# Expert token lists scattered to memory in the routing loop, and read back item by item, in a hybrid attention and mixture-of-experts layer

**Profiler page.** One profiled execution on the slowest core, in us unless ns is written; L12 is line 12 of the kernel. 1 busy time (PEld: TensorE's weight loads), 2 busy tenths in 40 slices (PEclk: granted clock), 3 DMA queues, 4 the chain that ended last, 5 costly groups with the idle time before them and its releaser, 6 DMA issues. The chain is left out here.

```text
span 2540.9 us, 39687 instructions
## 1 busy us (share of the span) xinstructions
PE 2284.9 (90%) x12695; PEld 1590.8 (63%) x12696; DVE 1870.1 (74%) x3378; ACT 1397.3 (55%) x1764; POOL 356.4 (14%) x254
## 2 busy tenths in 40 slices
PE   6996888888888967999999999999999999999993
PEld 4665555455555854677666667677677666667662
DVE  3334666677876666889887778899889887778883
ACT  3331444465654124676765656767677665557662
POOL 1110000000002201112121112121212212111211
PEclk9998999899998978999999999999999999999996
DMA  3001000000003524889878778889888777877974
GB/s 137 25 17 40 6 5 5 17 1 1 1 1 107 214 90 155 301 345 339 307 268 301 281 254 323 329 296 365 304 321 328 296 283 258 294 257 291 335 282 161
DMA packets 109749, 504.27 MB, mean 198 GB/s; under 512 B 12035, under 2 KB 21438, under 8 KB 75902
## 3 DMA queue, kind: packets, MB, share of 16 engines
q1 hardware_dynamic: 91358, 451.26, 46.4%
q0 software_dynamic: 16032, 43.92, 7.3%
q10 hardware_dynamic: 2304, 8.39, 0.8%
HBM read 467.22 MB, written 36.31 MB: 198 GB/s over the span
## 5 line engine op out<-in xcount | busy, mean ns | idle before, releaser
L1994 DVE TENSOR_TENSOR e_lo<-raw,e_hi 128x2048 fp32r<-128x2048 f32 x396 | 903.5, 2288 | 222.9 <-ACT e_hi L1915 221.7
L1915 ACT CAST e_hi<-raw 128x2048 fp32r<-128x2048 f32 x396 | 753.9, 1908 | 291.5 <-PE e_pU L1791 139.6
L1784 PE MATMUL e_pU<-e_hi,e_xhi 128*128 128x512 f32 x1056 | 314.3, 420 | 0.5 <-issue 0.4
L1784 PE MATMUL e_pU<-e_hi,e_xlo 128*128 128x512 f32 x1056 | 288.5, 395 | 0.0
L1791 PE MATMUL e_pU<-e_lo,e_xhi 128*128 128x512 f32 x1056 | 285.0, 392 | 0.0
L1784 PEld LDWEIGHTS e_pU<-e_hi,e_xhi 128*128 128x128 f32 x1056 | 186.5, 191 | 113.4 <-issue 65.0
L1784 PEld LDWEIGHTS e_pU<-e_hi,e_xlo 128*128 128x128 f32 x1056 | 202.0, 191 | 45.8
L1791 PEld LDWEIGHTS e_pU<-e_lo,e_xhi 128*128 128x128 f32 x1056 | 200.1, 189 | 43.2
L1727 POOL DMA_INDIRECT acc<-e_y,e_idx x33 | 62.5, 1894 | 913.9 <-ACT e_y L1938 913.9
L1784 PE MATMUL e_pD<-e_hi,e_hhi 128*128 128x512 f32 x528 | 159.0, 423 | 1.5 <-DVE e_hlo L2000 1.5
L1784 PE MATMUL e_pD<-e_hi,e_hlo 128*128 128x512 f32 x528 | 143.4, 393 | 0.0
(11 more groups left out here) (378 smaller groups left out, 3724.0 us busy)
## 6 DMA issues: line engine op xcount, KB each, us to landing
raw<-in_moe_w SPq DMA_DIRECT2D x396, 1024.0 KB, 7.8
x_t<-in_x SPq DMA_DIRECT2D x8, 512.0 KB, 3.4
raw<-in_w_out SPq DMA_DIRECT2D x8, 512.0 KB, 5.8
r_x<-in_x SPq DMA_DIRECT2D x8, 512.0 KB, 4.7
acc<-r_h ACTq DMA_DIRECT2D x8, 512.0 KB, 5.3
hn<-r_hn ACTq DMA_DIRECT2D x8, 512.0 KB, 4.4
f_h<-acc SPq DMA_DIRECT2D x8, 512.0 KB, 8.1
out<-f_o SPq DMA_DIRECT2D x8, 512.0 KB, 4.2
```

The costliest lines, as they stand in the source:

```text
L1784: last = T.matmul(bank(out, b), a[:, k, :], hi[sl][:, c0 + 512 * b:c0 + 512 * b + 512], start=first and a is a_hi and (k, c0) == steps[0], ...
L1915: nc.scalar.copy(hi[sl][:], raw[r][:]).then_inc(hi_ready, 1)
L1994: V.tensor_tensor(lo[sl][:], raw[r][:], hi[sl][:].bitcast(F32), ALU.subtract).then_inc(lo_ready, 1)
```

**Timings so far.**

| | before |
|---|---|
| time, median of 3 (lowest to highest) | 2552.51 us (2546.48 to 2555.53) |
| the profiled execution's own time | 2542.66 us |
| its span | 2540.9 us, mean granted clock 0.960 |
| TensorE busy (PE) | 2284.9 us, 90% |
| VectorE busy (DVE) | 1870.1 us, 74% |
| ScalarE busy (ACT) | 1397.3 us, 55% |
| GpSimd busy (POOL) | 356.4 us, 14% |
| scatters of results with row numbers e_idx | x33, 33 items |

**Reference program.**

```python
def moe_ffn(h, router_w, router_b, w1, b1, w2, b2):      # N = 1024 tokens, 32 experts, TOP_K = 4
    logits = (xt @ router_w + router_b)
    top_val, top_idx = lax.top_k(logits, TOP_K)
    gate = jax.nn.softmax(top_val, axis=-1)
    # for every expert e: tok = the tokens that chose it, g = their gates
    hcat = xt[tok] @ w1[e] + b1[e]                        # 1024 -> 2048
    a = jnp.minimum(hcat[:, :D_FF], SWIGLU_LIMIT)
    up = jnp.clip(hcat[:, D_FF:], -SWIGLU_LIMIT, SWIGLU_LIMIT)
    glu = a * jax.nn.sigmoid(SWIGLU_ALPHA * a)
    y = (((up + 1.0) * glu) @ w2[e] + b2[e]) * g[:, None] # 1024 -> 1024
    # out[tok] += y
```

**Modification.** In the routing loop each tile is now counted as it is done (`count`, `places`), and GpSimd scatters the tile's token numbers, four per token, into a list in DRAM with SPAN = 1120 entries for each expert; unused entries keep the number of a dump row. The gates are stored in DRAM behind each quarter row of the normed x. In `experts`, `pick`, `prepare` and `addresses` are gone. GpSimd loads the token numbers of an item from the list with five small DMAs (`load_idx`), VectorE derives the row numbers from them (`keep_idx`), GpSimd gathers the wider rows, and VectorE copies the gates out of the gathered rows (`keep_gates`).

```diff
+SPAN = CAP * (MORE + 1)
+WITH_GATES = QUARTER + NE
@@ route, SyncE @@
+            sp.wait_ge(gated, 1)
+            of_gates = R["hn"][0:SEQ].rearrange("(t p) (j c) -> p t j c", p=P, j=GROUPS)
+            for j in range(GROUPS):
+                sp.dma_start(of_gates[:, :, j, QUARTER:], lg[:]).then_inc(gates_out, 16)
+            sp.wait_ge(gates_out, 16 * GROUPS)
@@ route, GpSimd @@
+            def scatter(t):
+                pool.wait_ge(placed, t + 1)
+                for k in range(TOPK):
+                    pool.indirect_dma_start(R["list"], bass.IndirectOffsetOnAxis(at_i[:, t, k:k + 1], 0), tok[:, t, :], None
+                                            ).then_inc(listed, 16)
...
+            pool.wait_ge(listed, 16 * TOPK * NT)
@@ route, TensorE @@
+            def count(t):
+                hold(pe, took_r, t + 1, passed)
+                nc.tensor.matmul(pP[:], C["before"][:], took_b[:], start=True, stop=True)
+                nc.tensor.matmul(pC[:], C["ones_b"][:], took_b[:], start=True, stop=True).then_inc(posd, 1)
-            pe.wait_ge(took_r, 1)
-            for j in range(NT):
-                nc.tensor.matmul(pC[:], C["ones_b"][:], took_b[:, j, :], start=(j == 0), stop=(j == NT - 1))
...
@@ route, VectorE @@
+            def places(t, S):
+                hold(dve, posd, t + 1, passed)
+                S.mark(V.tensor_tensor(at[:], pP[:], base[:], ALU.add))
+                S.wait(dve)
+                S.mark(V.tensor_tensor(at_k[:], hot[:], B(at[:].unsqueeze(1), [P, TOPK, NE]), ALU.mult))
+                S.mark(V.tensor_tensor(base[:], pC[:], base[:], ALU.add))
+                S.wait(dve)
+                S.mark(V.tensor_reduce(at_f[:], at_k[:], AX_X, ALU.add))
+                hold(dve, S.sem, S.base + S.n, passed)
+                V.tensor_copy(at_i[:, bass.ds(t, 1), :], at_f[:].unsqueeze(1)).then_inc(placed, 1)
@@ experts, GpSimd @@
-            def gather(i):
-                hold(pool, idx_ready, i + 1, passed)
+            def load_idx(at):
+                pool.dma_start(idx_next[:, 0:1], R["list"][bass.ds(at, P), :]).then_inc(idx_in, 16)
+                for j in range(GROUPS):
+                    pool.dma_start(rest_row[REST * j:REST * j + REST], R["list"][P:, :][bass.ds(at, REST), :]
+                                   ).then_inc(idx_in, 16)
+            def idx_free(i):
+                for b in range(2):
+                    pool.wait_ge(gathered[b], 16 * i)
+                hold(pool, idx_kept, i, passed)
+            def gather(i, turned):
+                if turned is not None:
+                    hold(pool, filled, turned, passed)
+                    hold(pool, gate_read, i, passed)
+                hold(pool, idx_kept, i + 1, passed)
                 pool.indirect_dma_start(x0[:], None, R["hn"], bass.IndirectOffsetOnAxis(idx_next[:, 0:1], 0)
                                         ).then_inc(gathered[0], 16)
...
-            gather(0)
-            gather(1)
+            load_idx(0)
+            gather(0, None)
+            idx_free(1)
+            load_idx(SPAN)
+            gather(1, 3)
             with pool.Fori(1, last) as n:
-                gather(n + 1)
+                idx_free(n + 1)
+                load_idx(pool.value_load(one(W.tab[0:1, bass.ds(n + 1, 1), 3:4]), min_val=0, max_val=NE * SPAN - CAP))
+                gather(n + 1, fill_x(n) + 3)
                 scatter(n - 1)
@@ experts, TensorE @@
                 def between_up(p):
-                    if p == 0:
-                        pick(n + 1, fill_pick(n))
@@ experts, VectorE @@
-            def prepare(i, ts):
...
-            def addresses(i, S, f):
...
+            def keep_idx(i):
+                hold(dve, idx_in, IDX * i + IDX, passed)
+                V.scalar_tensor_tensor(idx_next[:, 1:2], rest_row[:], float(GROUPS), W.group[:], ALU.mult, ALU.add)
+                V.tensor_copy(rows[:, bass.ds(i, 1), 0:1], idx_next[:, 0:1].unsqueeze(1))
+                V.scalar_tensor_tensor(rows[:, bass.ds(i, 1), 1:2], rest_row[:].unsqueeze(1), float(GROUPS),
+                                       W.group[:].unsqueeze(1), ALU.mult, ALU.add).then_inc(idx_kept, 1)
+            def keep_gates(i):
+                e = expert(dve, i)
+                for b, x in enumerate((x0, x1)):
+                    hold(dve, gathered[b], 16 * i + 16, passed)
+                    last = V.tensor_copy(gates[:, bass.ds(i, 1), b:b + 1],
+                                         x[:, QUARTER:WITH_GATES][:, bass.ds(e, 1)].unsqueeze(1))
+                last.then_inc(gate_read, 1)
@@ in the loop over items, behind part p @@
                     if p == 1:
+                        keep_idx(n + 1)
                         dve.wait_ge(sg_ready, n)
                         S.mark(V.tensor_tensor(sg[:], g[:], sg[:], ALU.mult))
...
-                    if p == 4:
-                        addresses(n + 1, S, fill_pick(n))
+                    if p == 9:
+                        keep_gates(n + 1)
...
-                    if p == 6:
-                        prepare(n + 2, range(0, NT // 2))
-                    if p == 8:
-                        prepare(n + 2, range(NT // 2, NT))
```

More of the change, by code:

```diff
@@ L1248, in route @@
         hnT = M.sb("r_hnT", [P, KT, P])
+        base, at, at_k = M.sb("r_base", [P, NE]), M.sb("r_at", [P, NE]), M.sb("r_atk", [P, TOPK, NE])
+        at_f, at_i = M.sb("r_atf", [P, TOPK]), M.sb("r_ati", [P, NT, TOPK], I32)
+        tok_f, tok = M.sb("r_tokf", [P, NT]), M.sb("r_tok", [P, NT, 1], I32)
+        spare = M.sb("r_spare", [P, CAP], I32)
+        over, row = M.sb("r_over", [P, GROUPS]), M.sb("r_row", [P, 1])
         lg_t, top_t, top_i = M.sb("r_lgt", [P, NE]), M.sb("r_top", [P, 8]), M.sb("r_topi", [P, 8], U32)
@@ L1262, in route @@
         pL = M.ps("r_pL", [P, NE])
-        pP, pC = M.ps("r_pP", [P, NT, NE]), M.ps("r_pC", [P, NE])
+        pP, pC = M.ps("r_pP", [P, NE]), M.ps("r_pC", [P, NE])
         s = lambda x: M.sem("r_" + x)
@@ L1269, in route @@
         zero, z_out, own, e_in, e_out, took_r, posd = s("z"), s("zout"), s("own"), s("ein"), s("eout"), s("took"), s("pos")
-        passed, known, w_rounded, w_split = s("passed"), s("known"), s("whi"), s("wlo")
+        passed, known, w_rounded, w_split = s("passed"), s("tok"), s("whi"), s("wlo")
+        spared, spares_out, placed, listed, gated, gates_out = (s(x) for x in ("spare", "spout", "place", "list", "gate", "gout"))
         b_in, b_own, b_split = s("bin"), s("bown"), s("bsplit")
@@ L1295, in _ @@
             sp.wait_ge(zero, 1)
-            for d in (R["acc"], R["hn"]):
-                for i in range(DUMP // P):
-                    sp.dma_start(d[SEQ + i * P:SEQ + (i + 1) * P, :], zeros).then_inc(z_out, 16)
+            quarters = lambda x: x.rearrange("p (j c) -> p j c", j=GROUPS)
+            for i in range(DUMP // P):
+                rows = slice(SEQ + i * P, SEQ + (i + 1) * P)
+                sp.dma_start(R["acc"][rows, :], zeros).then_inc(z_out, 16)
+                of_x = quarters(R["hn"][rows, :])
+                sp.dma_start(of_x[:, :, 0:QUARTER], quarters(zeros)).then_inc(z_out, 16)
+                sp.dma_start(of_x[:, :, QUARTER:], quarters(zeros[:, 0:GROUPS * NE])).then_inc(z_out, 16)
+            sp.wait_ge(spared, 1)
+            HALF = NE * SPAN // CAP // 2
+            sp.dma_start(R["list"].rearrange("(p b r) c -> p b (r c)", p=HALF, b=2),
+                         spare[0:HALF].unsqueeze(1).to_broadcast([HALF, 2, CAP])
+                         ).then_inc(spares_out, 16)
             for t in range(1, NT):
@@ L1323, in _ @@
             stage(0, 1)
[L1324 to L1327, removed]
+            def scatter(t):
[3 more added lines that the diff above has]
+                                            ).then_inc(listed, 16)
+            pool.wait_ge(known, 1)
+            for t in range(1, NT):
                 for h in range(2):
@@ L1330, in _ @@
                     stage(t, h)
+                if t == 3:
+                    pool.wait_ge(spares_out, 16)
+                if t >= 3:
+                    scatter(t - 3)
+            scatter(NT - 3)
+            scatter(NT - 2)
+            scatter(NT - 1)
+            pool.wait_ge(listed, 16 * TOPK * NT)
         @block.tensor
@@ L1383, in _, with tile @@
             pe.wait_ge(rld, 48)
-            with pe.Fori(1, NT) as t:
+            def tile(t, counted):
                 products(t, (0, 1, 2, 3))
+                if counted:
+                    count(t - 2)
                 turn(t - 1)
@@ L1389, in _ @@
                 products(t, (6, 7))
+            tile(1, False)
+            with pe.Fori(2, NT) as t:
+                tile(t, True)
             turn(NT - 1)
+            count(NT - 2)
             router(NT - 1)
-            pe.wait_ge(took_r, 1)
-            for j in range(NT):
-                nc.tensor.matmul(pC[:], C["ones_b"][:], took_b[:, j, :], start=(j == 0), stop=(j == NT - 1))
[L1397 to L1401, removed]
+            count(NT - 1)
         @block.scalar
```

(181 more changed lines are left out.)

47 lines of the change are left out of this document (12 added, 35 removed).

**After the run.** Slower: a run takes 21.8% more time than it did.

| | before | after |
|---|---|---|
| time, median | 2554.02 us (2546.48 to 2558.26, 4 runs) | 3105.26 us (3102.26 to 3113.09, 4 runs) |
| ratio to before | | 1.2185 (95% interval 1.2157 to 1.2213) |
| span of the profiled execution | 2540.9 us | 3106.0 us |
| mean granted clock | 0.960 | 0.885 |
| TensorE busy | 2284.9 us, 90% | 2346.5 us, 76% |

The median of before is here that of the runs beside the changed kernel. VectorE has 84.7 us less to do, as the change meant, and the kernel is 551 us slower.

A forecast was written before the change was run, and what follows sets the result against it. TensorE was taken as nearly full at 44.5 us an item; 44.5 + 22.6 + 3 - 0.6 = 69.5 us, 31 items paying 25 us extra: +775 us, plus 10 us hand-over. Forecast 3330 us, 8 in 10 between 3170 and 3470.

The forecast's parts named there:

- the chain and where it ends: Expert items: index load waits for the scatter's landing, VectorE for the load, TensorE for the low part; 31 of 33 pay.
- TensorE's stall: Each paying expert item: TensorE wants the low part at 1529.11, gets it at 1551.7, and stands for 22.6 us.
- the restart: After each item's stall, TensorE restarts at the lower clock level (1.2 GHz): an estimated 3 us added.
- the removed work: Per expert item: 16 small matmuls, 0.56 us of TensorE, and some 4 us of VectorE go; about 18 us in all.
- From the issue of the five index loads to VectorE going on: Expert item: five loads at 1.0 us of issue each, then some 2.5 us to land, from 1539.14 to 1546.6.
- From the start of the scatter to the first load: Expert item: scatter starts at 1524.77, GpSimd is free to issue the index loads at 1539.14; 14.4 us.
- From VectorE going on to the low part: Expert item: 0.4 us of small copies and 4.7 us of VectorE work, so the low part is there at 1551.7.
- Where TensorE runs dry: Expert item: TensorE wants the missing low part at 1529.11, put at 4.3 us behind the scatter's start.
- The hand-over from routing: Between routing and experts: lists must land and be read back, perhaps another 10 us against the removed first lookup.
- what would be left without the wait: Strongest opposing case: index load ahead of the scatter or landing in time; only removed work counts, about 2525 us.

**Why the direction was right and the size was not.**

**The cause of the slowdown is a wait in VectorE's order, not the added work.** VectorE holds, behind the second weight part of each item, for token numbers whose load GpSimd issues only after an older item's scatter has landed. It makes no low part meanwhile, TensorE runs dry, and the scatter that the next load waits for hangs on TensorE in turn, so the stall comes back in every item: VectorE stood 701.0 us for the numbers, and TensorE 498.1 us for the low part. With the loads issued ahead of the scatter, and the gates read out of the gathered rows in the following iteration, the kernel took 2550.2 us beside 2549.5 us of before, with all added operations in place. With the loads ahead of the scatter alone it took 2647.6 us. With GpSimd's order as changed, but VectorE asking for the numbers behind part 8 and reading the gates an iteration later, it took 2670.7 us, and with the loads issued twice 3198.9 us against 3105.3 us.

**The sum of the slowdown.** The profiled span grew by 565.1 us. TensorE was idle for 503.5 us more (759.5 against 256.0), of which 498.1 us are its waits for the low part, where there were none. It was busy for 61.6 us more, though 17.8 us of small matmuls had been taken from it. Against the kernel with the same operations and no such wait, the up projection's matmuls and those of the rest that share its parts took 63.2 us more (1086.8 against 1023.6), while those of the down projection, which lie behind no such stall, took the same (450.7 against 450.3). The 63.2 us are the lower clock: it was 0.50 in the item shown, and four of these matmuls took 2.07 us there instead of 1.10.

**Right: the chain and where it ends.** The prediction said that the load comes behind the landing of the scatter, that TensorE stands for the third low part of the up projection, and that 31 of the 33 items pay. The waits show 31 of them. In the item shown, whose scatter starts at 1508.53, VectorE stood 23.39 us up to 1523.93, while ScalarE had written the last of the next high parts by 1512.76. On such an order the Trainium skill, Perfetto Trace Analysis, section Tensor Engine Instruction (MATMUL, LD_WEIGHTS), says that ScalarE, VectorE and GpSimd are strict FIFO; the trace agrees.

**Wrong: the size of an item's stall.** The prediction put TensorE's stall at 22.6 us and the restart at 3, 25 us an item with the removed work off, and so the time at 3330 us (its terms add up to 3338) with 3170 as the lower end. Measured was 3105.26 us: the mean stall was 16.1 us (498.1 / 31), and an item grew by 17.4 us in the mean (62.5 - 45.1). The 7.6 us between 25 and 17.4 are spread over its terms. The means here are over the 31 stalls; the item shown has the shortest of them, 13.0 us.

- From the issue of the five index loads to VectorE going on: put at 7.5 us (five at 1.0 us, the price of an indirect gather of 128 rows, and 2.5 us to land); measured 4.1 us in the mean, 4.06 in the item shown (1519.87 to 1523.93). One load issues in 0.61 us and the four others in 2.04 us together. This is the largest error, 3.4 us an item. The Trainium skill, DMA: Bandwidth & Descriptors, section Anatomy of one DMA — SWDGE (gpsimd) path, gives about 2.0 us of fixed cost for one DMA on GpSimd's path. The changed kernel's medians from issue to landing, 2.2 and 1.8 us, lie there, and those of the kernel in which VectorE asked later, 4.8 and 5.0 us, do not; there the measurement decides.
- From the start of the scatter to the first load: put at 14.4 us as before; measured 12.4 us in the mean, 2.0 less. The scatters landed sooner, in 8.1 us (median) against 10.7 before. Over the experts the DMA engines were 0.63 busy against 0.81 before; that this is the reason no run shows.
- From VectorE going on to the low part: put at 5.1 us, measured 4.7 us.
- Where TensorE runs dry: put at 4.3 us behind the scatter's start, measured 5.1 us in the mean. In the item shown it is 7.1 us (1515.60 - 1508.53), because TensorE has 24 matmuls of the item's rest (2.78 us) to do there; the item that the prediction read had none there. The means add up to the mean stall: 12.4 + 4.1 + 4.7 - 5.1 = 16.1 us.
- The restart at the lower clock: put at 3 us, measured 63.2 / 31 = 2.0 us. The clock of 0.69 beside which the 3 us stood was that of a stretch with 1.13 of 5 us busy itself, and not of what followed it.
- The hand-over from routing: put at 10 us; all that comes ahead of the first scatter made 6.6 us.

**Wrong: what would be left without the wait.** The prediction gave 2525 us for a kernel in which the loads do not wait for the scatter; its own 18 us of removed work would give 2535 us. With only that undone it took 2647.6 us. The second hold, for the gathered rows, was in the diff and was not costed; it showed only once the first was gone. And with both gone it took 2550.2 us: the 17.8 us of small matmuls taken from TensorE bought nothing. TensorE's busy time fell by only 2.3 us (2284.9 to 2282.6), because the products for the experts were dearer by about as much: in the up projection 893.8 us against 887.8, in the down projection 450.3 against 444.6, in the rest of the down projection 70.7 against 66.8, together 15.6 us. From 1500 to 1700 us four matmuls of the up projection took mostly 1.07 us before, and 1.10 us after the change, with and without the stall. Why they were dearer no run shows.

**What to carry to other kernels.**

When work goes from an engine's own arithmetic to a load on another engine's queue, ask two things before its price: behind what does that queue issue it, and where in its own order does the reader hold for it. A hold in front of the work that the bottleneck needs costs, in every iteration, what the engine's lead does not cover, however small the load: 701.0 us of holding on VectorE cost TensorE 498.1 us here. Issue such loads an iteration ahead, and read what arrives an iteration later. Cost every hold in the diff, as one may hide the next, and take a load's time from a stretch as loaded as the one in which it will run.

**What was not expected of the hardware.**

- The same small loads landed in 1.8 to 2.2 us (medians) in the changed kernel, where the DMA engines had run dry, and in 3.2 to 5.0 us in the three kernels without the stall, with the weight loads running.
- A direct DMA of 128 numbers issued on GpSimd in 0.61 us, and four of 32 numbers in 2.04 us together, where an indirect one of 128 rows took 1.0 to 3.3 us in the changed kernel.
- Around the stall of 13.0 us the granted clock was 0.50 to 0.51 from 1520 to 1535 us. The matmuls behind the stalls, with a mean of 397 ns in the kernel without them, had a mean of 429 ns.
